# Output projection of a two-layer encoder: first column quarter in another matmul order, one weight split moved, router logits moved

## The chip, the cores and the metric

The kernel runs on one core of one Trainium2 chip. The metric is the device time of one execution in microseconds (us). Five engines run side by side with queues of their own and meet only at semaphores: PE (TensorE, matrix products), DVE (VectorE), ACT (ScalarE), POOL (GpSimd) and SP (SyncE, which here issues the large DMA transfers). PE writes its results to eight PSUM banks, called bank 0 to bank 7.

## The reference, cut to what matters

```python
for l in range(DEPTH):                      # 2 layers, 256 tokens x 1024 channels
    h = h + hybrid_mixer(rmsnorm(h, norm_mix[l]), ...)
    h = h + hierarchical_moe(rmsnorm(h, norm_ffn[l]), ...)
# end of hybrid_mixer: three attention branches are gated and summed, then projected
merged = sigmoid(ga) * (ya @ w_pa) + sigmoid(gb) * (yb @ w_pb) + sigmoid(gc) * (yc @ w_pc)
return merged @ w_o                         # w_o: 1024 x 1024
# start of hierarchical_moe: 20 router logits for each token (4 groups, 16 experts)
g_logits = xf @ wg + bg ; e_logits = xf @ we + be
```

The change touches only `merged @ w_o`, the residual add of its result into `h`, and the order in which the router logits are computed behind it.

## The kernel before, in words

Products need nearly full f32 precision, so a product of f32 matrices is made of three cheaper ones. A matrix X is split into X_hi (rounded by a copy on ACT) and X_lo = X - X_hi (a subtraction on DVE), and the product is hi*hi + lo*hi + hi*lo. For the output projection the merged activations (`m`, 1024 channels by 256 tokens, kept as eight channel chunks k = 0..7 of 128) become `m_hi` and `m_lo`, in four parts of two chunks each; `w_o` is cut into four column quarters ("out 0" to "out 3", 256 output columns each), and each quarter's weights become `w_hi`, `w_lo` in two halves (chunks 0 to 3, chunks 4 to 7). The w_hi/w_lo buffers hold two quarters, so ACT may only split quarter n+2 when PE has finished quarter n (semaphore `out_pe`).

One list, `TIMELINE`, gives the order of steps; each engine's program walks through it and writes down its own share. Each engine executes its queue strictly in that order, so a step that waits holds everything behind it. The end of the list for a layer is: the last gate unit, the last branch product (PE L1038) with its gating on DVE (L1796) and its sum into `xh` (L1803), the activation parts 2 and 3 (`m_parts`: ACT L1507 makes m_hi, DVE L1690 makes m_lo), out 0, out 1, the transposes of residual quarter 0 (PE L764), out 2, transposes of quarter 1, logit 0, out 3, and the last transposes and logits.

In each quarter PE walks token tile by token tile (tt = 0, 1: 128 tokens each), and inside a tile by channel halves: eight matmuls with w_hi (L1068: for each chunk k one with m_hi and one with m_lo), then four with w_lo (L1076). So a quarter is 2 tiles x 2 halves x 12 = 48 matmuls. Out 0 waits before every second chunk of tile 0 until that part of m_lo is there (`m_lo_v`). Both tiles of out 0 lie side by side in bank 1, and DVE adds them into `h` with one instruction of 128x512 (L1823).

On DVE the step of each unit n carries the w_lo split of unit n+2 (L1649, two instructions). So the step of the last gate unit carries the split of out 1, and it stands ahead of the gating L1796, the sum L1803 and the last two m_lo parts.

Near the end, out 3 is computed tile by tile: between the L1068 and L1076 matmuls of its last half PE computes the logits of quarter 2 (both tiles) and of quarter 3 for tile 0 (L775, each program instruction of 128x20 shows as two in the trace). Then `out_pe` is signalled, DVE adds the last tile (L1816), PE transposes it (L786), DVE copies it (L1682), PE computes the last logits (L775), and DVE starts the router chain (L1835). PE then runs 18 matmuls whose result nobody reads (L792) while DVE works out the routing.

SP loads the experts' weights (L568) behind this: place 0 of the ring is the slot of w_o quarter 0, place 1 that of quarter 1, and each is loaded once that quarter's w_lo split is done (`lo_v`); DVE's m_lo parts 2 and 3 wait for `m_hi_s`.

Of the kernel before, what the change touches and what calls it, by code (L numbers as in the profile page):

```python
# [30 lines left out]
ALU = mybir.AluOpType  # L31
# [3 lines left out]
P = 128  # L35
T = 256
TT = T // P
D = 1024
KD = D // P
# [146 lines left out]
N_UNITS = len(UNITS)  # L186
# [82 lines left out]
def build(nc, x, w_in, na_rpb, lam_q1, lam_k1, lam_q2, lam_k2, diff_subln, w_pa, w_pb, w_pc, w_o,  # L269
          norm_mix, norm_ffn, router_group_w, router_group_b, router_expert_w, router_expert_b,  # L270
          w1, w3, w2, norm_final, consts, out):
    with ExitStack() as ctx:
# [205 lines left out]
        def part_of(parts, n, half):  # L478

            at = (n % 2) * 2048 + half * 1024  # L480
            return parts[:, at:at + 1024].rearrange("p (k n) -> p k n", k=halves(n)[0])
# [259 lines left out]
        def _(pe):  # L741
# [66 lines left out]
            for l in range(DEPTH):  # L808
# [4 lines left out]
                for kind, br, n in TIMELINE:  # L813
# [200 lines left out]
                    elif kind == "ms":  # L1014
                        o = bank[7 if n % 2 == 0 else 4]
                        pe.wait_ge(S["msq_s"], l * B_HEADS + n + 1)
                        at = T - n // 2 * T
                        pe.matmul(o[:, at:at + T], msq[:, :], square[:, n % 2, :], start=True, stop=True,
                                  skip_group_check=True).then_inc(S["ms_pe"], 1)
                    elif kind == "branch":  # L1020
                        w_at = AT[{"A": "pa", "B": "pb", "C": "pc"}[br], 0]
                        kk = 2 if br == "C" else 4
                        w = ring_view(SLOT_OF[w_at], kk, D)
                        if n % 4 == 0:
                            arrived(w_at, l)
                        if n == 0:
                            pe.wait_ge(S["unit_s"], l * N_UNITS + GATE0)
                            pe.wait_ge(S["y_s"], l * 6 + 4)
                        if n == 4:
                            pe.wait_ge(S["yb_p"], l * B_HEADS + 4)  # L1030
                        if n == 8:
                            pe.wait_ge(S["y_s"], l * 6 + 6)
                        if n > 0:
                            pe.wait_ge(S["mix_v"], l * 12 + n)
                        for c2 in range(2):
                            c = 2 * (n % 4) + c2
                            for k in range(kk):
                                last = pe.matmul(bank[0][:, c2 * T:c2 * T + T], w[:, k, c * P:c * P + P],  # L1038
                                                 y_of[br][:, k, :], start=(k == 0), stop=(k == kk - 1))
                        last.then_inc(S["branch_pe"], 1)  # L1040
                    elif kind == "out":
                        u = N_UNITS + n
                        if n == 0:
                            pe.wait_ge(S["unit_s"], l * N_UNITS + N_UNITS)
                        if n == 1:
                            pe.wait_ge(S["mix_v"], l * 12 + 12)
                        if n >= 2:
                            pe.wait_ge(S["h_v"], l * 4 + n - 1)
                        for tt in range(TT):
                            o = bank[(n + 1) % 2][:, tt * 256:tt * 256 + 256]  # L1050
                            if n == 3 and tt == 1:
                                last.then_inc(S["out_first"], 1)
                                pe.wait_ge(S["h_v"], l * 4 + 3)
                                o = bank[1][:, 0:256]
                                turn_h(l, 2)
                            for half in range(2):
                                if n == 3 and tt == 1 and half == 1:
                                    turn_last(l, 0)
                                    logit(l, 1)
                                w_h, w_l = part_of(w_hi, u, half), part_of(w_lo, u, half)  # L1060
                                if tt == 0:
                                    pe.wait_ge(S["hi_s"], l * (2 * N_SPLIT) + 2 * u + half + 1)
                                for k in range(4 * half, 4 * half + 4):
                                    if n == 0 and tt == 0 and k % 2 == 0:

                                        pe.wait_ge(S["m_lo_v"], l * 4 + k // 2 + 1)
                                    for m in (m_hi3, m_lo3):
                                        pe.matmul(o, m[:, k, tt * P:tt * P + P], w_h[:, k - 4 * half, :],  # L1068
                                                  start=(k == 0 and m is m_hi3), stop=False)
                                if tt == 0:  # L1070
                                    pe.wait_ge(S["lo_v"], l * (2 * N_SPLIT) + 2 * u + half + 1)
                                if n == 3 and tt == 1 and half == 1:
                                    logit(l, 2)
                                    logit(l, 3, (0,))
                                for k in range(4 * half, 4 * half + 4):
                                    last = pe.matmul(o, m_hi3[:, k, tt * P:tt * P + P], w_l[:, k - 4 * half, :],  # L1076
                                                     start=False, stop=(k == KD - 1))
                        last.then_inc(S["out_pe"], 1)
                    elif kind == "turn_h" and n == 3:
                        turn_last(l, 1)  # L1080
                    elif kind == "turn_h" and n < 2:
                        turn_h(l, n)
                    elif kind == "logit" and n == 0:
                        logit(l, 0)
                    elif kind == "logit" and n == 3:
                        logit(l, 3, (1,))

# [518 lines left out]
        def _(dve):  # L1608
# [43 lines left out]
            for l in range(DEPTH):  # L1652
# [31 lines left out]

                for kind, br, n in TIMELINE:
                    if kind == "unit":
                        split_lo(n + 2, l)
                    elif kind == "m_parts":
                        dve.wait_ge(S["m_hi_s"], l * 4 + n + 1)
                        V.tensor_tensor(m_lo[:, 512 * n:512 * n + 512], xh[:, 512 * n:512 * n + 512],  # L1690
                                        m_hi[:, 512 * n:512 * n + 512].bitcast(F32), ALU.subtract).then_inc(S["m_lo_v"], 1)
                    elif kind == "vectors":
                        dve.wait_ge(S["small_in"], (l + 1) * N_LOADS * 16)

                        chain(V.tensor_tensor(subg, subg, cf[:, bass.ds(l * 2 + (C_LINIT + 1), 1)], ALU.mult))
                        V.tensor_tensor(lam_pr[0:DH, :], vec[:, 0:2], vec[:, 2:4], ALU.mult).then_inc(S["lam_v"], 1)

                        w = wr.rearrange("p (k e) -> p k e", e=20)
                        chain(V.tensor_tensor(w, w, bc(gain2.unsqueeze(2), [P, KD, 20]), ALU.mult))
                    elif kind == "soft" and br == "B" and n == 0:  # L1700
                        dve.wait_ge(S["lam_s"], l + 1)
                        chain(V.tensor_tensor(lam, lam_e[:, 0:1], lam_e[:, 1:2], ALU.subtract))
                        chain(V.tensor_tensor(lam, lam, cf[:, bass.ds(l * 2 + C_LINIT, 1)], ALU.add))
# [102 lines left out]
                    elif kind == "out":  # L1806
                        if n < 2:
                            split_lo(N_UNITS + n + 2, l)
                        if n == 3:
                            for tt in range(TT):  # L1810
                                if tt == 0:
                                    dve.wait_ge(S["out_first"], l + 1)
                                else:
                                    dve.wait_ge(S["out_pe"], l * 4 + 4)
                                hs = h3[:, tt, 256 * n:256 * n + 256]
                                V.scalar_tensor_tensor(hs, bank[tt][:, 0:256], 0.5, hs, ALU.mult,  # L1816
                                                       ALU.add).then_inc(S["h_v"] if tt else S["h_first"], 1)
                                if tt == 0:
                                    turned_last(0)
                            continue  # L1820
                        dve.wait_ge(S["out_pe"], l * 4 + n + 1)
                        hs = h3[:, :, 256 * n:256 * n + 256]
                        V.scalar_tensor_tensor(hs, bank[(n + 1) % 2][:, :].rearrange("p (t d) -> p t d", t=TT), 0.5, hs,  # L1823
                                               ALU.mult, ALU.add).then_inc(S["h_v"], 1)
# [237 lines left out]
```

## Time and profile before

| what | us |
|---|---|
| time of the kernel, median of 3 runs | 1104.47 (1102.85 to 1104.99) |
| profiled execution, its own time | 1103.65 |
| span of that execution | 1101.8 |
| PE busy | 1062.5 (96%) |
| DVE busy | 543.8 (49%) |
| ACT busy | 368.1 (33%) |
| POOL busy | 117.7 (11%) |

The span runs from the first to the last instruction; the execution's own time is 1.85 us longer. Busy time is the union of an engine's instructions; matmuls overlap in the pipeline (one starts every 0.12 us at 128x256 and is recorded as 0.28 us long), so PE's busy share says little on how dense its work is. "PEclk" and "granted clock" are the share of TensorE's full clock that it was given: 1.00 is 2.4 GHz, 0.50 is 1.2 GHz. Layer 0's output projection starts at 285.43 us of the span, layer 1's at 837.73 us.

### The profile page before, as it was taken

The page shows a single profiled execution, that of the slowest core. Times are in us where ns is not written, and L with a number is a line of the kernel's source. Part 1 is how long each engine was busy: PE and PEld are TensorE (multiplying, and loading weights), DVE is VectorE, ACT ScalarE, POOL GpSimd, SP SyncE. Part 2 cuts the span into 40 slices and gives each one's busy share as a digit, 9 for nine tenths or more (in the row PEclk, how much of TensorE's full clock was granted, in tenths as well). Part 3 has the DMA queues.
Part 4 walks back from the last instruction along what each step waited for, and adds up shares of the span by engine and source line. Part 5 has one row for each costly group of instructions (what it writes and reads, how often), then busy time and mean ns, then how long its engine had stood idle before and what let it go on. Part 6 is the DMA issues. An engine that isn't in the chain of part 4 may idle for free.

```text
span 1101.8 us, 17770 instructions
## 1 busy us (share of the span) xinstructions
PE 1062.5 (96%) x7173; PEld 781.7 (71%) x7185; DVE 543.8 (49%) x965; ACT 368.1 (33%) x730; POOL 117.7 (11%) x103
## 2 busy tenths in 40 slices
PE   6999999999989999999989999999999999999997
PEld 5988889999974545454569988899999745454543
DVE  4486876444445323233365868764444453232333
ACT  5475654323431111111164655543234311111112
POOL 2232330010010000000012323200100100000000
PEclk9999999999999999999999999999999999999999
DMA  9894433436686999999977543335266869999993
GB/s 308 276 310 153 149 125 110 192 115 255 256 329 281 429 426 428 427 426 427 372 252 243 168 153 129 121 134 191 99 252 254 351 278 429 428 428 426 427 426 115
DMA packets 71106, 305.79 MB, mean 278 GB/s; under 512 B 4272, under 2 KB 22800, under 8 KB 58288
## 3 DMA queue, kind: packets, MB, share of 16 engines
q1 hardware_dynamic: 69568, 302.95, 70.3%
q0 software_dynamic: 880, 0.63, 0.5%
q8 instruction: 59, 0.97, 0.4%
q10 hardware_dynamic: 576, 1.05, 0.3%
q14 instruction: 23, 0.19, 0.0%
HBM read 303.96 MB, written 3.04 MB: 279 GB/s over the span
## 4 chain that ended last, share of the span: by engine, by line
PE 84%; DVE 8%; ACT 4%; issue 3%; DMA 1%; SPq 0%; DVEq 0%; ACTq 0%
PE bank L859 29%; PE bank L1148 11%; PE bank L1215 10%; PE bank L1168 10%; PE bank L1038 6%; PE bank L1113 3%; DVE w_lo L1649 2%; PE bank L1231 2%; ACT w_hi L1337 1%; PE bank L1068 1%; PE bank L1233 1%; DVE sm L1738 1%; PE bank L929 1%; DMA ring<-in_w_in 1%; PE bank L963 1%
## 5 line engine op out<-in xcount | busy, mean ns | idle before, releaser
L1649 DVE TENSOR_TENSOR w_lo<-ring,w_hi 128x1024 fp32r<-128x1024 f32 x148 | 188.4, 1286 | 170.7 <-ACT w_hi L1337 170.4
L859 PE MATMUL bank<-xn_hi,w_hi 128*128 128x256 f32 x832 | 210.3, 290 | 0.5 <-DVE xn_lo L1670 0.5
L1337 ACT ACTIVATE w_hi<-ring 128x1024 fp32r<-128x1024 f32 x148 | 154.7, 1056 | 161.0 <-PE bank L859 142.7
L859 PE MATMUL bank<-xn_lo,w_hi 128*128 128x256 f32 x832 | 204.3, 283 | 0.0
L859 PEld LDWEIGHTS bank<-xn_hi,w_hi 128*128 128x128 f32 x832 | 159.0, 191 | 6.1 <-issue 3.3
L859 PEld LDWEIGHTS bank<-xn_lo,w_hi 128*128 128x128 f32 x832 | 159.2, 191 | 0.2
L859 PE MATMUL bank<-xn_hi,w_lo 128*128 128x256 f32 x832 | 116.8, 283 | 0.6 <-DVE w_lo L1649 0.6
L859 PEld LDWEIGHTS bank<-xn_hi,w_lo 128*128 128x128 f32 x832 | 107.3, 192 | 0.8 <-DVE w_lo L1649 0.8
L1937 DVE SCALAR_TENSOR_TENSOR y_lo<-bank,sm,y_hi 128x512 fp32r<-128x512 f32 x34 | 25.5, 749 | 99.6 <-ACT y_hi L1569 99.6
L1215 PE MATMUL bank<-ring,zone_t 128*64 128x512 f32 x320 | 71.3, 596 | 0.0
L1569 ACT ACTIVATE y_hi<-bank,sm 128x512 fp32r<-128x512 f32 x34 | 23.4, 687 | 104.1 <-PE bank L1215 101.2
L1913 DVE SCALAR_TENSOR_TENSOR zone_t<-bank,sm,zone_t 128x512 f32<-128x512 f32 (+1 forms) x17 | 12.5, 735 | 84.7 <-ACT zone_t L1545 84.7
L1931 DVE SCALAR_TENSOR_TENSOR zone_y<-bank,sm,zone_t 128x256 f32<-128x256 f32 x32 | 21.9, 684 | 62.9 <-PE bank L1148 62.9
L1550 ACT ACTIVATE zone_t<-bank 128x256 f32<-128x256 f32 x16 | 6.1, 383 | 138.5 <-PE bank L1183 138.5
L1215 PEld LDWEIGHTS bank<-ring,zone_t 128*64 128x64 f32 x320 | 21.9, 137 | 40.5 <-issue 40.2
L1468 ACT ACTIVATE zone_p<-bank,sm 128x256 f32<-128x256 f32 x64 | 29.5, 471 | 59.4 <-DVE sm L1744 34.5
L859 PE MATMUL bank<-w_hi,xn_hi 128*128 128x512 f32 (+1 forms) x128 | 47.2, 376 | 1.8 <-ACT zone_b L1437 1.3
L859 PE MATMUL bank<-w_hi,xn_lo 128*128 128x512 f32 (+1 forms) x128 | 45.6, 365 | 0.0
L1038 PE MATMUL bank<-zone_y,ring 128*128 128x256 f32 x192 | 44.1, 379 | 0.0
L1947 DVE TENSOR_TENSOR h<-bank,h 128x512 f32<-128x512 f32 x68 | 42.2, 683 | 2.6 <-PE bank L1233 0.5
L1215 PE MATMUL bank<-early,zone_t 128*64 128x512 f32 x128 | 43.4, 598 | 0.0
L1545 ACT ACTIVATE zone_t<-bank,sm 128x512 f32<-128x512 f32 (+1 forms) x17 | 11.5, 676 | 90.1 <-PE bank L1168 86.5
(295 smaller groups left out, 1853.9 us busy)
## 6 DMA issues: line engine op xcount, KB each, us to landing
ring<-in_w SPq DMA_DIRECT2D x56, 2048.0 KB, 19.4
early<-in_w SPq DMA_DIRECT2D x32, 2048.0 KB, 17.4
ring<-in_w_in SPq DMA_DIRECT2D x31, 2048.0 KB, 8.8
tenth<-in_w SPq DMA_DIRECT2D x11, 2048.0 KB, 16.1
ring<-in_w_o SPq DMA_DIRECT2D x8, 1024.0 KB, 8.4
ring<-in_w_in SPq DMA_DIRECT2D x4, 1024.0 KB, 7.1
ring<-in_w_pa SPq DMA_DIRECT2D x2, 2048.0 KB, 7.9
ring<-in_w_pb SPq DMA_DIRECT2D x2, 2048.0 KB, 8.6
```

The lines of the kernel that those rows point to most:

```text
L859: last = pe.matmul(o, lhs, rhs, start=(first and k == ks[0] and w is w_h and x_ is xn_hi3), stop=(done and low == 1 and k == ks[-1]))
L1038: last = pe.matmul(bank[0][:, c2 * T:c2 * T + T], w[:, k, c * P:c * P + P], y_of[br][:, k, :], start=(k == 0), stop=(k == kk - 1))
L1113: last = pe.matmul(bank[banks[step]][:, (c % 2) * T:(c % 2) * T + T], xh_parts[part][:, tt, c * P:c * P + P], sel[tt][:, :], start=(part = ...
L1148: last = pe.matmul(bank[5 + 2 * part][i * CAP:i * CAP + CAP, 0:T], xgT[k // 4][:, k % 4, at:at + CAP], cols, start=(k == 0), stop=(k == KD ...
L1168: last = pe.matmul(o[i * CAP:i * CAP + CAP, :], tokens[:, at:at + CAP], w[i][:, k, :], start=(k == 0), stop=(k == KD - 1))
L1215: last = pe.matmul(bank[6 + dh][i * CAP:i * CAP + CAP, :], hT[:, f, i * CAP:i * CAP + CAP], w[i][:, f, dh * 512:dh * 512 + 512], start=(f ...
L1337: nc.scalar.activation(part_of(w_hi, n, half), weights_of(n, half), ACT.Copy).then_inc(S["hi_s"], 1)
L1468: last = nc.scalar.activation(prob[:, s, tt, :], o[:, tt * T:tt * T + T], ACT.Exp, bias=bias, scale=SCALE, accum_out=acc)
L1569: nc.scalar.activation(y_hi[:, dh * 512:dh * 512 + 512], bank[6 + dh][:, :], ACT.Copy, scale=gate_of).then_inc(S["m_y_s"], 1)
L1649: V.tensor_tensor(part_of(w_lo, n, half), weights_of(n, half), part_of(w_hi, n, half).bitcast(F32), ALU.subtract).then_inc(S["lo_v"], 1)
L1937: V.scalar_tensor_tensor(y_lo[:, dh * 512:dh * 512 + 512], bank[6 + dh][:, :], gate_of, y_hi[:, dh * 512:dh * 512 + 512].bitcast(F32), ALU ...
L1947: V.tensor_tensor(hs, bank[(6 if dh else 2) + tt][:, :], hs, ALU.add).then_inc(S["m_add_v"], 1)
```

## The change

It has three parts, each done once in each of the two layers.

1. Out 0 has its own code on PE. The channel half is now the outer loop and the token tile the inner one, so that all 24 matmuls on chunks 0 to 3 come first, then the 24 on chunks 4 to 7. As two open sums then exist at a time, tile 0 stays in bank 1 and tile 1 goes to bank 7. DVE adds out 0 into `h` with two instructions of 128x256, one a bank, instead of one.
2. On DVE the w_lo split of out 1 moves from ahead of the last gating to behind the last m_lo part.
3. In out 3, only logit 2 of tile 0 stays between the L1068 and L1076 matmuls. Logit 2 of tile 1 moves behind `out_pe`, ahead of the last transposes; logit 3 of tile 0 moves behind those transposes.

```diff
@@ PE, out @@
                         if n == 0:
                             pe.wait_ge(S["unit_s"], l * N_UNITS + N_UNITS)
+                            for half in range(2):
+                                w_h, w_l = part_of(w_hi, u, half), part_of(w_lo, u, half)
+                                pe.wait_ge(S["hi_s"], l * (2 * N_SPLIT) + 2 * u + half + 1)
+                                for tt in range(TT):
+                                    o = bank[7 if tt else 1][:, 0:256]
+                                    for k in range(4 * half, 4 * half + 4):
+                                        if tt == 0 and k % 2 == 0:
+                                            pe.wait_ge(S["m_lo_v"], l * 4 + k // 2 + 1)
+                                        for m in (m_hi3, m_lo3):
+                                            pe.matmul(o, m[:, k, tt * P:tt * P + P], w_h[:, k - 4 * half, :],
+                                                      start=(k == 0 and m is m_hi3), stop=False)
...
+                            last.then_inc(S["out_pe"], 1)
+                            continue
...
                                 if n == 3 and tt == 1 and half == 1:
-                                    logit(l, 2)
-                                    logit(l, 3, (0,))
+                                    logit(l, 2, (0,))
...
                     elif kind == "turn_h" and n == 3:
+                        logit(l, 2, (1,))
                         turn_last(l, 1)
...
                     elif kind == "logit" and n == 3:
-                        logit(l, 3, (1,))
+                        logit(l, 3)
@@ DVE @@
                     if kind == "unit":
-                        split_lo(n + 2, l)
+                        if n < N_UNITS - 1:
+                            split_lo(n + 2, l)
                     elif kind == "m_parts":
...
+                        if n == 3:
+                            split_lo(N_UNITS + 1, l)
@@ DVE, out @@
                         dve.wait_ge(S["out_pe"], l * 4 + n + 1)
+                        if n == 0:
+                            for tt in range(TT):
+                                hs = h3[:, tt, 0:256]
+                                last = V.scalar_tensor_tensor(hs, bank[7 if tt else 1][:, 0:256], 0.5, hs, ALU.mult, ALU.add)
+                            last.then_inc(S["h_v"], 1)
+                            continue
```

What stands on DVE around the last gating, layer 0. L1649 is a w_lo split, L1796 the gating, L1803 the sum, L1690 an m_lo part, L1823 the add into `h`. Before:

```order
L1690 TENSOR_TENSOR m_lo<-xh,m_hi 128x512 [waits m_hi_s]
L1649 TENSOR_TENSOR w_lo<-ring,w_hi 128x1024 [waits hi_s] x2
L1796 SCALAR_TENSOR_TENSOR zone_s<-zone_s,bank 128x512 [waits unit_s,branch_pe]
L1803 TENSOR_TENSOR xh<-xh,zone_s 128x512 [waits mix_v,mix_p]
L1690 TENSOR_TENSOR m_lo<-xh,m_hi 128x512 [waits m_hi_s,sum_v]
L1690 TENSOR_TENSOR m_lo<-xh,m_hi 128x512 [waits m_hi_s]
L1649 TENSOR_TENSOR w_lo<-ring,w_hi 128x1024 [waits hi_s] x2
L1823 SCALAR_TENSOR_TENSOR h<-bank,h 128x2x256 [waits out_pe]
```

And after the change, where the same instructions have the lines L1665, L1815, L1822, L1707 and L1844:

```order
L1707 TENSOR_TENSOR m_lo<-xh,m_hi 128x512 [waits m_hi_s]
L1815 SCALAR_TENSOR_TENSOR zone_s<-zone_s,bank 128x512 [waits unit_s,branch_pe]
L1822 TENSOR_TENSOR xh<-xh,zone_s 128x512 [waits mix_v,mix_p]
L1707 TENSOR_TENSOR m_lo<-xh,m_hi 128x512 [waits m_hi_s,sum_v]
L1707 TENSOR_TENSOR m_lo<-xh,m_hi 128x512 [waits m_hi_s]
L1665 TENSOR_TENSOR w_lo<-ring,w_hi 128x1024 [waits hi_s] x4
L1844 SCALAR_TENSOR_TENSOR h<-bank,h 128x256 [waits out_pe]
L1844 SCALAR_TENSOR_TENSOR h<-bank,h 128x256
```

The two splits of out 1 left their place ahead of the gating and now stand with the two of out 2, and the add into `h` has become two.

What stands on PE at the end of out 3, from the last w_hi matmul to the first of the 18 idle ones (L792); L1076 are the w_lo matmuls, L786 the transposes, L775 the logits, where zone_y holds quarter 2 and zone_s quarter 3. Before:

```order
L1068 MATMUL bank<-w_hi,m_lo 128x256
L775 MATMUL bank<-cur,zone_y 128x20 [waits hT_in_s]
L775 MATMUL bank<-cur,zone_y 128x20 x3
L775 MATMUL bank<-cur,zone_s 128x20 [waits hT_in_v]
L775 MATMUL bank<-cur,zone_s 128x20
L1076 MATMUL bank<-w_lo,m_hi 128x256 x4
L786 MATMUL bank<-cf,h 128x128 [waits hT_in_s,h_v]
L786 MATMUL bank<-cf,h 128x128
L775 MATMUL bank<-cur,zone_s 128x20 [waits hT_in_v]
L775 MATMUL bank<-cur,zone_s 128x20
L792 MATMUL bank<-cb 128x512 x18
```

And after the change, where the w_hi and w_lo matmuls are L1084 and L1091:

```order
L1084 MATMUL bank<-w_hi,m_lo 128x256
L775 MATMUL bank<-cur,zone_y 128x20 [waits hT_in_s]
L775 MATMUL bank<-cur,zone_y 128x20
L1091 MATMUL bank<-w_lo,m_hi 128x256 x4
L775 MATMUL bank<-cur,zone_y 128x20 x2
L786 MATMUL bank<-cf,h 128x128 [waits hT_in_s,h_v]
L786 MATMUL bank<-cf,h 128x128
L775 MATMUL bank<-cur,zone_s 128x20 [waits hT_in_v]
L775 MATMUL bank<-cur,zone_s 128x20
L775 MATMUL bank<-cur,zone_s 128x20 [waits hT_in_v]
L775 MATMUL bank<-cur,zone_s 128x20
L792 MATMUL bank<-cb 128x512 x18
```

Of six logit matmuls ahead of the last four w_lo matmuls two are left; two stand behind them and two behind the transposes.

## Rows read from the trace of the kernel before

**Rows 1.** Chain that ended last, shares of the span by engine

```profile
PE 84%; DVE 8%; ACT 4%; issue 3%; DMA 1%; SPq 0%; DVEq 0%; ACTq 0%
```

**Rows 2.** PE in order of time, layer 0: start, us, instruction, [idle before <-releaser]

```profile
283.89 1.89 PE L1038 MATMUL bank<-zone_y,ring 128*128 128x256 f32 x8
285.43 0.47 PE L1068 MATMUL bank<-w_hi,m_hi 128*128 128x256 f32 x1
285.74 0.28 PE L1068 MATMUL bank<-w_hi,m_lo 128*128 128x256 f32 x1
...
286.57 0.64 PE L1076 MATMUL bank<-w_lo,m_hi 128*128 128x256 f32 x4
289.15 0.36 PE L1068 MATMUL bank<-w_hi,m_hi 128*128 128x256 f32 x1 [1.95 <-DVE m_lo L1690]
...
295.14 0.28 PE L1068 MATMUL bank<-w_hi,m_hi 128*128 128x256 f32 x1
...
300.90 0.60 PE L764 MATMUL bank<-cf,h 128*128 128x128 f32 x4
```

**Rows 3.** Stretches: length, busy PE, PEld, DVE, ACT, POOL, granted clock, DMA share, GB/s

```profile
285.43:295.30 9.87, 7.92 (x52) 7.66 (x51) 3.87 (x5) 2.84 (x5) 0.00 (x0) 0.83 0.89 342
837.73:846.12 8.39, 6.44 (x52) 6.18 (x51) 3.87 (x5) 2.84 (x5) 0.00 (x0) 1.00 0.86 334
...
290.40:293.80 3.40, 3.40 (x18) 3.40 (x17) 0.00 (x0) 0.06 (x1) 0.00 (x0) 0.50 1.01 424
```

**Rows 4.** DVE in order of time, layer 0

```profile
285.66 1.23 DVE L1649 TENSOR_TENSOR w_lo<-ring,w_hi 128x1024 fp32r<-128x1024 f32 x1 [2.07 <-ACT w_hi L1337]
286.81 0.68 DVE L1796 SCALAR_TENSOR_TENSOR zone_s<-zone_s,bank 128x512 f32<-128x512 f32 x1
287.59 0.69 DVE L1803 TENSOR_TENSOR xh<-xh,zone_s 128x512 f32<-128x512 f32 x1
288.31 1.36 DVE L1690 TENSOR_TENSOR m_lo<-xh,m_hi 128x512 fp32r<-128x512 f32 x2
296.49 2.36 DVE L1649 TENSOR_TENSOR w_lo<-ring,w_hi 128x1024 fp32r<-128x1024 f32 x2 [6.82 <-ACT w_hi L1337]
```

**Rows 5.** ACT in order of time, layer 0

```profile
285.53 0.62 ACT L1507 ACTIVATE m_hi<-xh 128x512 fp32r<-128x512 f32 x1
```

**Rows 6.** PE in order of time, end of out 3, layer 0

```profile
316.37 0.97 PE L775 MATMUL bank<-cur,zone_y 128*128 128x20 f32 x8
317.18 0.60 PE L775 MATMUL bank<-cur,zone_s 128*128 128x20 f32 x4
317.63 0.72 PE L1076 MATMUL bank<-w_lo,m_hi 128*128 128x256 f32 x4
318.87 0.44 PE L786 MATMUL bank<-cf,h 128*128 128x128 f32 x2 [0.52 <-DVE h L1816]
319.82 0.62 PE L775 MATMUL bank<-cur,zone_s 128*128 128x20 f32 x4 [0.52 <-DVE zone_s L1682]
```

**Rows 7.** DVE in order of time, the same stretch

```profile
318.39 0.42 DVE L1816 SCALAR_TENSOR_TENSOR h<-bank,h 128x256 f32<-128x256 f32 x1 [3.25 <-PE bank L1076]
...
320.56 0.38 DVE L1835 SCALAR_TENSOR_TENSOR sm<-bank,sm,cur 128x20 f32<-128x20 f32 x2 [0.20 <-PE bank L775]
```

**Rows 8.** PE in order of time, last logits of layer 1

```profile
870.63 1.05 PE L775 MATMUL bank<-cur,zone_s 128*128 128x20 f32 x4 [0.52 <-DVE zone_s L1682]
```

**Rows 9.** SP queue in order of time: expert weights into places 0 and 1

```profile
286.85 0.97 SPq L568 DMA_DIRECT2D ring<-in_w  x2
```

**Rows 10.** Stretches (columns as in rows 3): transfers behind out 0, and expert phase

```profile
289.50:314.00 24.50, 23.62 (x186) 23.32 (x185) 7.84 (x9) 12.57 (x27) 4.86 (x3) 0.93 1.02 431
340.00:525.00 185.00, 184.60 (x1120) 90.76 (x1118) 59.11 (x105) 24.02 (x54) 0.00 (x0) 1.00 1.00 426
```

**Rows 11.** PE's waits, 331 to 560 us, longest first: total us, times, longest

```profile
PE bank L1113 <- DVE zone_p L1904: 0.8, 1, 0.8
```

**Rows 12.** PE in order of time, layer 0's first expert product

```profile
331.22 0.65 PE L1168 MATMUL bank<-ring,zone_p 128*64 128x512 f32 x2
```

More of the change, by code:

```diff
@@ L1044, in _ @@
                             pe.wait_ge(S["unit_s"], l * N_UNITS + N_UNITS)
+                            for half in range(2):
[9 more added lines that the diff above has]
+                                                      start=(k == 0 and m is m_hi3), stop=False)
+                                    if tt == 0:
+                                        pe.wait_ge(S["lo_v"], l * (2 * N_SPLIT) + 2 * u + half + 1)
+                                    for k in range(4 * half, 4 * half + 4):
+                                        last = pe.matmul(o, m_hi3[:, k, tt * P:tt * P + P], w_l[:, k - 4 * half, :],
+                                                         start=False, stop=(k == KD - 1))
+                            last.then_inc(S["out_pe"], 1)
+                            continue
                         if n == 1:
@@ L1063, in _ @@
                                 for k in range(4 * half, 4 * half + 4):
-                                    if n == 0 and tt == 0 and k % 2 == 0:
-                                        pe.wait_ge(S["m_lo_v"], l * 4 + k // 2 + 1)
                                     for m in (m_hi3, m_lo3):
```

## The prediction

> **What bounds the kernel now.** I read the page's chain that ended last first: 84% of it is PE, 8% DVE, 4% ACT [rows 1]. So time is won where PE waits, runs at a lower clock, or does work that others wait for; an instruction saved on DVE or ACT counts only where PE waits for it. Then I read PE in order of time from the last branch product to the end of out 0. Its first twelve matmuls start at 285.43, the next group starts at 289.15 after 1.95 us of idleness that DVE's m_lo (L1690) ends [rows 2]. The stretches of out 0 in the two layers show the same work (52 PE records, of which some belong to neighbours) in 9.87 us in layer 0 and 8.39 us in layer 1 [rows 3]. The difference of 1.48 us is the clock: from 290.40 to 293.80 the granted clock is 0.50, that is 1.2 GHz, while layer 1's stretch has 1.00 throughout [rows 3]. It fell after PE had stood idle for m_lo.
>
> Why is m_lo late? On DVE in order of time, the second w_lo split of out 1 runs from 285.66 to 286.89, the gating L1796 starts at 286.81 in its shadow, the sum at 287.59, and both m_lo parts from 288.31 to 289.67 [rows 4]. The branch product that the gating needs ended at 283.89 + 1.89 = 285.78 [rows 2]. So the split, which PE wants only in out 1, holds the gating by about 1.0 us. The rest of the stall is PE's order: it wants chunks 4 to 7 after 12 matmuls although another 12, on tile 1 and chunks 0 to 3, are ready.
>
> Last I read the end of out 3: twelve logit records from 316.37 to 317.63, 1.26 us, stand ahead of the last four w_lo matmuls, and then PE idles twice for 0.52 us, for the add L1816 and for the copy L1682 [rows 6, 7].
>
> **Part 1 and 2, out 0.** What would it take without a stall? Out 1 starts at 295.14 and the transposes behind it at 300.90 [rows 2]: 5.76 us for 48 matmuls, 0.12 each. The first matmul of out 0 takes longer to get under way (0.31 to the next start instead of 0.12, [rows 2]), about 0.18 more, and the last ends 0.16 after its group's issue time (four L1076 take 0.64, their starts 0.48). That is 5.76 + 0.18 + 0.16 = 6.10 us from first start to `out_pe`.
>
> Does m_lo arrive in time? In the new order PE asks for part 2 after 24 matmuls, at 285.43 + 0.18 + 24 x 0.12 = 288.49, and for part 3 four matmuls later, at 288.97. On DVE the gating now starts right behind the branch product; DVE follows PE at such a place within 0.04 us (L1076 ends at 318.35, L1816 starts at 318.39, [rows 6, 7]). So: gating 285.83 to 286.51; sum 0.10 later as now, 286.61 to 287.30; ACT's m_hi for part 2 is long done (286.15, [rows 5]), part 3's runs from 287.33 to 287.96; m_lo parts from 287.33, 1.36 for both, so 288.02 and 288.69. PE starts some 0.15 after an m_lo part ends (289.00 against 289.15, [rows 2, 4]). Ready times for PE: 288.17 and 288.84, wanted at 288.49 and 288.97. The second has only 0.13 us to spare. I take no stall; the bounds are -0.05 and +0.4 a layer, since a gating that follows a branch product without a split between them isn't in this trace.
>
> So layer 0 saves 9.87 - 6.10 = 3.77 us, of which 1.48 is the clock, and layer 1 saves 8.39 - 6.10 = 2.29 us.
>
> The moved split: its two instructions now run behind the m_lo parts, from 288.69 to 288.69 + 2.36 = 291.05 (length of a pair in rows 4). PE wants the first in out 1 after eight matmuls, at 291.37 + 0.96 = 292.33; the first is there by 289.9. Behind it on DVE waits only the split of out 2, which cannot start before ACT's w_hi, itself released by `out_pe` (now 295.30, then 291.53) plus 1.1 us, so 292.7. It costs nothing; if DVE were 1.6 us later it would begin to cost. The SP queue also waits for this split: the weights into place 1 are issued with those of place 0 from 286.85 [rows 9] and would now go at 291.1. Ahead of them two expert tiles of 2 MB wait for the same DMA engines, which work at 431 GB/s without a gap from 289.5 on [rows 10]; two tiles are 4.2 MB, 9.8 us, to 299.3. So the tile comes into the line 8 us before the line is empty and its landing does not move.
>
> The add into `h` in two instructions: one of 128x256 takes 0.42 (L1816, [rows 7]), one of the same operation on 128x512 takes 0.68 (L1796, [rows 4]). The two cost 0.84 at most, and 0.76 if they overlap by the 0.08 us that a w_lo pair shows (two of 1.23 take 2.36, [rows 4]). That is 0.08 to 0.16 more; it sits on the way to the ACT work that PE's logit 0 waits for later, so I count 0.1 a layer. All that follows in outs 1 to 3 hangs on `out_pe` and moves with it. PE's writes into bank 7 instead of bank 1 change no duration that I can name: its previous reader, the last attention product's copy, is long done.
>
> **Part 3, the logits.** Of the 12 records ahead of the last w_lo matmuls, 4 stay. Eight take 317.18 - 316.37 = 0.81 and four 317.63 - 317.18 = 0.45 [rows 6], so eight leave for 0.85 us, and `out_pe` comes that much earlier. Four of them go into the 0.52 us before the transposes (they take 0.41 to issue), four into the 0.52 us before the last logits. Both fit, the first with 0.1 to spare. DVE's router chain starts 0.20 us after it could, on the last logits [rows 7], and they move with `out_pe`. So 0.85 a layer, bounded by 0.6 (each filled gap overflows by 0.1) and 0.85. That wait of 0.20 us also says that the root, which ACT and DVE make from the same add, is ready before the logits, so nothing else comes last.
>
> **Sum.** 3.77 + 2.29 - 2 x 0.1 + 2 x 0.85 = 7.56 us. The profiled execution took 1103.65 with a span of 1101.8; 1103.65 - 7.56 = 1096.1. It stood 0.82 under the median 1104.47, from which the same sum gives 1096.9. I say 1096.5.
>
> **Rivals.**
>
> *A second late wait (m_lo still binds).* If the gating starts later than I think, or part 3 waits for m_hi, PE stalls before chunk 6. For: only 0.13 us of slack. Against: every link is a measured row. At 0.4 us a layer the gain is 6.8: 1097.3.
>
> *The low clock moves instead of going.* The same 1.95 us stall cost the clock in layer 0 and not in layer 1 [rows 3], and the clock also was at half for layer 1's last logits (1.05 us instead of 0.62, [rows 6, 8]). So the fall is not set by the program alone, and it may come back at the end of out 3, where light logits and waits for DVE remain. There it costs little, since DVE's chain leads. If a low stretch of 3.4 us falls on dense matmuls instead it costs up to 1.7. The gain is then 5.9 to 6.1: 1098. The Trainium skill, "TensorE: Matmul & The Clock Gate", section "HAM oscillation — how this bites in real kernels", says that it is idle gaps clearly longer than this one that bring the array back to its slow clock; by it the stall of 1.95 us would not be the cause, the slow stretch would stay, and the sum would be 7.56 - 1.48 = 6.08, hence 1097.6. The trace speaks against that as the whole rule: the fall came 1.2 us behind that stall.
>
> *The experts' weights absorb it.* In the expert phase the DMA engines are at 1.00 of their time at 426 GB/s [rows 10]. If that feed bound the end, an earlier start of PE would only wait for it. Against: PE waits for no landing there, its longest wait is 0.8 us for DVE [rows 11], and the feed itself is started by PE's first expert product, so it moves along. If all were absorbed: 1103.6, no change.
>
> *Slower.* The place is ring place 1, whose load now waits for the moved split. Were its 2 MB to land after PE's first expert product wants them, PE would stop there, ahead of everything else. Price: each microsecond of lateness, twice. It decides from a landing after some 331.2 - 4.6 = 326.6 us, where 331.22 is that product's start now [rows 12]; by the line above it lands at 299.3 + 4.9 = 304.2. It would need 22 us, and another 3.8 a layer to eat the gain and more: 1107 say.
>
> *It does not do what it says* would show as the same 1.95 us; the order of instructions excludes it.
>
> **How the numbers follow.** Forecast as worked out (1095 to 1097.5) 0.62; m_lo still late 0.10 (1097 to 1099); clock falling elsewhere 0.17 (1097.5 to 1100); absorbed 0.07 (1101 to 1104); slower 0.03; larger gain, because layer 1's end also keeps its clock, 0.01. 0.2% is 2.2 us, about what a measurement of this kernel tells from no change, so faster means under 1102.3. Faster 0.91, same 0.06, slower 0.03. Runs of one kernel differ by 2 us here (1102.85 to 1104.99), so the range that holds 8 in 10 is 1094.0 to 1100.0.
>
> **What would show it.** Right: out 0 takes 6.1 to 6.3 us in both layers with no wait before chunk 4 and granted clock 1.00; DVE's gating starts at 285.8; twelve logit records become four ahead of the last L1091, and the waits for L1816 and L1682's successors are nearly filled. Wrong: a wait of PE on m_lo of more than 0.3 us, a half-rate stretch inside outs 0 to 3, a PE wait in out 1 on w_lo, or a wait of the first expert product on a landing. The forecast is wrong if the total gain is under 4 us or over 10.

## The result and the profile after

The changed kernel takes 1095.42 us (median of 4, 1094.91 to 1097.19) against 1104.73 for the kernel before on the same chip (1102.85 to 1105.46): a ratio of 0.9921 with a 95% interval of [0.9904, 0.9938], and 9.3 us less. Three more series (a series is a set of kernels timed on one chip beside the kernel before) gave ratios of 0.9926 [0.9912, 0.9939], 0.9929 [0.9916, 0.9943] and 0.9921 [0.9907, 0.9935]. The forecast was 1096.5, from a sum of 7.6 us.

The span of the profiled execution fell from 1101.8 to 1093.1 us. The stretches that answer to [rows 3], out 0 of layer 0 and of layer 1 in the changed kernel (length, busy PE, PEld, DVE, ACT, POOL, granted clock, DMA share, GB/s):

```profile
284.44:290.53 6.09, 6.09 (x52) 6.06 (x51) 5.01 (x6) 2.83 (x5) 0.00 (x0) 1.00 0.79 248
832.32:838.41 6.09, 6.09 (x52) 6.06 (x51) 5.01 (x6) 2.83 (x5) 0.00 (x0) 1.00 0.82 296
```

PE is busy for all of both, and both have the full clock. DVE there in order of time, which answers to [rows 4] and shows the add as well:

```profile
284.82 0.69 DVE L1815 SCALAR_TENSOR_TENSOR zone_s<-zone_s,bank 128x512 f32<-128x512 f32 x1 [4.42 <-PE bank L1038]
285.62 0.69 DVE L1822 TENSOR_TENSOR xh<-xh,zone_s 128x512 f32<-128x512 f32 x1
286.34 1.36 DVE L1707 TENSOR_TENSOR m_lo<-xh,m_hi 128x512 fp32r<-128x512 f32 x2
287.62 2.35 DVE L1665 TENSOR_TENSOR w_lo<-ring,w_hi 128x1024 fp32r<-128x1024 f32 x2
291.73 2.36 DVE L1665 TENSOR_TENSOR w_lo<-ring,w_hi 128x1024 fp32r<-128x1024 f32 x2 [1.76 <-ACT w_hi L1353]
294.01 0.75 DVE L1844 SCALAR_TENSOR_TENSOR h<-bank,h 128x256 f32<-128x256 f32 x2
```

The gating starts 0.38 us after out 0 does; it was 1.38 before (286.81 against 285.43, [rows 2, 4]). The m_lo parts are done 3.26 us after the start, and the moved split ends at 289.97, 0.4 us before out 1 begins. The end of out 3 on PE, which answers to [rows 6], where L1091 are the w_lo matmuls:

```profile
311.67 0.52 PE L775 MATMUL bank<-cur,zone_y 128*128 128x20 f32 x4
312.03 0.72 PE L1091 MATMUL bank<-w_lo,m_hi 128*128 128x256 f32 x4
312.59 0.52 PE L775 MATMUL bank<-cur,zone_y 128*128 128x20 f32 x4
313.27 0.44 PE L786 MATMUL bank<-cf,h 128*128 128x128 f32 x2 [0.16 <-DVE h L1835]
313.55 0.52 PE L775 MATMUL bank<-cur,zone_s 128*128 128x20 f32 x4
314.23 0.62 PE L775 MATMUL bank<-cur,zone_s 128*128 128x20 f32 x4 [0.16 <-DVE zone_s L1698]
```

Logits hold the last w_lo matmuls up for 0.36 us (311.67 to 312.03) instead of 1.26, and each wait of 0.52 is now 0.16.

Where the 8.7 us of span went, from starts of the same rows in the two traces (out 0's end is the end of its last w_lo matmul):

| stretch | layer | before | after | difference |
|---|---|---|---|---|
| start of span to out 0 | 0 | 285.43 | 284.44 | -0.99 |
| out 0 | 0 | 9.87 | 6.09 | -3.78 |
| end of out 0 to last logits | 0 | 24.52 | 23.70 | -0.82 |
| last logits to first expert product | 0 | 11.40 | 11.51 | +0.11 |
| experts, and layer 1 up to out 0 | 0, 1 | 506.51 | 506.58 | +0.07 |
| out 0 | 1 | 8.39 | 6.09 | -2.30 |
| end of out 0 to last logits | 1 | 24.51 | 23.71 | -0.80 |
| last logits to first expert product | 1 | 11.65 | 11.45 | -0.20 |
| experts to the end | 1 | 219.52 | 219.53 | +0.01 |

The first row isn't the change's: no instruction there differs, and over the fourteen profiled executions of this study out 0 of layer 0 began between 284.44 and 285.43, for kernels with and without the change.

### The profile page after: what moved, and what is told of

The parts are those of the page before. It is cut to its first block, busy times and chain, and to the rows that moved or that the text cites. A ratio compares the mean times of both kernels' runs of the same rounds, so it can differ in the third digit from the quotient of the medians.

```text
span 1093.1 us, 17772 instructions
## 1 busy us (share of the span) xinstructions
PE 1058.5 (97%) x7173; PEld 779.2 (71%) x7185; DVE 544.2 (50%) x967; ACT 367.8 (34%) x730; POOL 118.8 (11%) x103
## 4 chain that ended last, share of the span: by engine, by line
PE 84%; DVE 8%; ACT 4%; issue 3%; DMA 1%; SPq 0%; DVEq 0%; ACTq 0%
PE bank L859 29%; PE bank L1164 11%; PE bank L1231 10%; PE bank L1184 10%; PE bank L1038 6%; PE bank L1129 3%; DVE w_lo L1665 2%; PE bank L1247 2%; PE bank L1249 1%; ACT w_hi L1353 1%; DVE sm L1757 1%; PE bank L929 1%; PE bank L963 1%; PE bank L1084 1%; ACT zone_p L1484 1%
## 5 line engine op out<-in xcount | busy, mean ns | idle before, releaser
L1665 DVE TENSOR_TENSOR w_lo<-ring,w_hi 128x1024 fp32r<-128x1024 f32 x148 | 188.5, 1290 | 155.5 <-ACT w_hi L1353 155.4
```

The lines of the kernel that those rows point to most:

```text
L1665: V.tensor_tensor(part_of(w_lo, n, half), weights_of(n, half), part_of(w_hi, n, half).bitcast(F32), ALU.subtract).then_inc(S["lo_v"], 1)
```

## The experiments

**The changed kernel, timed in three more series.**

> The changed kernel itself, timed beside its parts. Theory (the gain is the sum of three places: stall of out 0 in both layers, half-rate stretch, logits): 7 to 9.5 us below the kernel before, out 0 at 6.1 us in both layers. Rival (a good part of the measured 9.3 us is not the change's, since layer 0's stretch ahead of out 0 was 1.0 us shorter in the profiled execution, where nothing was changed): the gain falls to 6 to 7.5 us over more rounds.

1095.71 us (1095.33 to 1096.08) against 1104.12 over 16 executions of the kernel before. The series with e7 gave 1095.66 against 1103.32, the one with e9 1095.90 against 1104.69:

> The changed kernel once more, as the measure for the variants of this series. Theory: 7 to 9.5 us below the kernel before, as in the other series; rival: under 7.

> The changed kernel beside it, as the measure on the same chip: 7.5 to 9 us below the kernel before. Rival, that the gain belongs to one chip or series: under 7.

So the gain is 7.7 to 8.8 us, and not a matter of the chip. The 1.0 us ahead of out 0 that came on top in the first pair of traces is not needed for it: in e0's profile out 0 begins at 284.87, in e7's at 285.10.

**Each part alone.** The order on PE, with the split of out 1 left ahead of the gating:

```diff
# against the changed kernel
-                        if n < N_UNITS - 1:
-                            split_lo(n + 2, l)
+                        split_lo(n + 2, l)
...
-                        if n == 3:
-                            split_lo(N_UNITS + 1, l)
# and the three logit lines as in the kernel before
```

> Only part 1: out 0 by channel halves, tiles in two banks, two adds; the split of out 1 stays ahead of the gating and the logits stay. Theory (the two causes of the stall overlap): m_lo part 2 comes at the same moment as before, 3.6 us after out 0 begins, and PE now wants it after 24 matmuls, 3.06 us in; a stall of about 0.66 and another of 0.2 ahead of chunk 6, so out 0 takes 6.9 to 7.0 us; against 8.39 that is 1.4 a layer, and the half-rate stretch of layer 0 (1.5) goes with most of the idleness: gain 2.8 to 4.3. Rival (the order alone is enough, the moved split gives nothing): out 0 at 6.1 to 6.3 us, gain 6 us.

The moved split, with PE as in the kernel before (the two DVE edits above the other way round):

> Only the moved split of part 2, with PE in the old order. Theory: m_lo part 2 is ready 1.0 us earlier, so the idleness of 1.95 falls to about 1.0 and out 0 takes 7.4 us; gain 1.0 a layer, 2.0, plus 1.5 if the half-rate stretch doesn't come: 2.0 to 3.5. Rival (moving the split is what removes the stall): out 0 at 6.1 to 6.4 us and a gain of 6.

Stretches of out 0 in the two layers, first of the kernel with the order alone:

```profile
284.83:291.78 6.95, 6.44 (x52) 6.18 (x51) 3.87 (x5) 2.84 (x5) 0.00 (x0) 1.00 0.77 252
834.58:841.53 6.95, 6.44 (x52) 6.18 (x51) 3.87 (x5) 2.83 (x5) 0.00 (x0) 1.00 0.81 302
```

then of the kernel with the moved split alone:

```profile
284.61:292.02 7.41, 6.44 (x52) 6.18 (x51) 5.00 (x6) 2.83 (x5) 0.00 (x0) 1.00 0.83 310
834.41:841.82 7.41, 6.44 (x52) 6.18 (x51) 5.00 (x6) 2.84 (x5) 0.00 (x0) 1.00 0.86 318
```

And PE's own waits, first in the kernel with the order alone, over 284 to 300 us:

```profile
PE bank L1055 <- DVE m_lo L1706: 0.5, 1, 0.5
```

then in the kernel with the moved split alone:

```profile
PE bank L1068 <- DVE m_lo L1691: 1.0, 1, 1.0
```

6.95 was expected as 6.9 to 7.0, and 7.41 as 7.4. Against 8.39 at full clock the order gives 1.44, the split 0.98, both together 2.30. They almost add, since each takes its own piece of one wait: the order moves the moment at which m_lo is wanted, the split the moment at which it comes. Both rivals, that one of the two does it all, fall. In time the kernels took 1099.32 (ratio 0.9964 [0.9951, 0.9978]) and 1100.37 (0.9971 [0.9961, 0.9980]): 4.8 and 3.7 us below 1104.12 by the medians (4.0 and 3.2 by the ratios), more than the 2.9 and 2.0 that the stretches give. That surplus is taken up below.

**The logits alone.** The kernel before with the logit edits:

> Only part 3, the logits in the waits. Theory: out_pe of quarter 3 comes 0.85 to 0.9 us earlier in each layer and all behind it moves along; gain 1.7 to 1.8 us. The stall of out 0 stays at 1.95. Rival (the moved logits delay the transposes or the last logits by as much as they save): under 0.5 us. Since 1.8 us is 0.16%, a null by time isn't against the theory; the distance from the last L1068 to L1835 decides.

1102.36 us, ratio 0.9980 [0.9967, 0.9993]: 1.8 us. From the end of out 0 to the last logits it takes 23.63 us in both layers, against 24.52 and 24.51. The stall is as it was, and in this execution it is out 0 of layer 1 that meets a half-rate stretch, not that of layer 0. Out 0 of the two layers, and PE in layer 1 behind the stall:

```profile
284.88:293.27 8.39, 6.44 (x52) 6.18 (x51) 3.87 (x5) 2.84 (x5) 0.00 (x0) 1.00 0.88 326
836.26:846.10 9.84, 7.89 (x52) 7.70 (x51) 3.87 (x5) 2.84 (x5) 0.00 (x0) 0.83 0.90 346
...
839.99 0.41 PE L1068 MATMUL bank<-w_hi,m_hi 128*128 128x256 f32 x1 [1.95 <-DVE m_lo L1690]
```

The second window ends 0.07 us behind out 0 (its last w_lo matmul ends at 846.03), so out 0 took 9.77 there, 1.38 more than at full clock; in layer 0 of the kernel before it was 1.48. So the clock can fall behind the stall in one layer or the other, in one execution and not in the next. The same execution has a second stretch at 0.50, from 324.7 to 328.1 us, far behind the stall, on the matmuls that gather each expert's tokens in layer 0: from the last logits to the first expert product it takes 12.89 us there, against 11.40 in the kernel before.

**The stall filled instead of removed.**

```diff
                                if tt == 0:
                                    pe.wait_ge(S["hi_s"], ...)
+                                if n == 0 and tt == 0 and half == 1:
+                                    keep_running(bank[4], 7)
```

> The kernel before with 7 matmuls that nobody reads (128x512 bf16, 0.21 us each, into bank 4) put into PE's wait for m_lo in out 0; nothing gets shorter by it. Theory (the half-rate stretch of layer 0 comes from the stall): out 0 takes 8.3 to 8.7 us in both layers with a granted clock of 1.00; the time falls by up to 1.5 us where the kernel before has the stretch. Rival (the half-rate stretch comes whatever PE does there): a stretch at 0.50 still lies in layer 0's out phase and nothing is gained.

Out 0 of the two layers, with PE busy but not a bit earlier:

```profile
285.36:293.75 8.39, 8.00 (x58) 6.78 (x58) 3.87 (x5) 2.85 (x5) 0.00 (x0) 1.00 0.87 332
836.25:844.64 8.39, 7.99 (x58) 6.78 (x58) 3.87 (x5) 2.85 (x5) 0.00 (x0) 1.00 0.84 314
```

Both at full clock and 8.39. The time is 1102.30 (11 executions) against 1103.32 (15), ratio 0.9989 [0.9980, 0.9998]. That is a small gain, its interval just clear of 1, with nothing made shorter. The mean granted clock says it more plainly: nine of its eleven executions had 0.997 or 0.998 and two 0.994 (1103.31 and 1104.00 us), while all fifteen of the kernel before had 0.993 to 0.996. So with the stall filled half-rate stretches still come, but less often.

How much of the change's gain is this? The executions of the kernel before in e0's series, each with its mean granted clock over the span:

| mean granted clock | executions | mean time |
|---|---|---|
| 0.993 | 7 | 1105.05 |
| 0.994 | 3 | 1104.06 |
| 0.995 | 3 | 1103.53 |
| 0.996 | 2 | 1103.28 |
| 0.997 | 1 | 1101.36 |

The executions of the changed kernel had 0.997 to 0.999 in all but two of 19. Part of such a mean costs nothing: in all fourteen traces the clock is at 0.50 again for the last 1.7 to 4.5 us of the span, behind PE's last matmul, which takes 0.001 to 0.002 off. The rest of the profiled execution's 0.996 is two stretches of 3.4 us, the one in out 0 of layer 0 and one from 870.6 to 874.0, on layer 1's last logits and idle matmuls; at 0.993 there must be three or more. So at least seven of the sixteen ran at half rate for longer than the profiled execution shows.

The parts that the stretches measure at full clock, 2 x 2.30, 0.82 and 0.80, sum to 6.2 us. One pair of profiles shows that sum without the clock: e4's (the stall filled, nothing shorter) and the changed kernel's in the same series (e7) have no half-rate stretch ahead of that last one, and took 1101.94 and 1095.66 us, 6.3 apart, of which 0.3 lies ahead of layer 0's out 0. The medians of that series are 7.7 apart, so there about 1.4 us are the clock's. The three later series gained 7.7 to 8.8; that all of the 1.5 to 2.6 us above 6.2 is what the clock gives back is inferred from this pair and from the table. The surplus of the order and of the split alone would be of the same kind (it is counted in each, so the three parts' gains, 4.8 + 3.7 + 1.8 = 10.3, sum to more than the whole).

**Two more moves.** PE still waited 0.95 us before logit 0. Logit 0 moves into out 3:

```diff
+                                if n == 3 and tt == 0 and half == 1:
+                                    logit(l, 0)
...
-                    elif kind == "logit" and n == 0:
-                        logit(l, 0)
```

> The changed kernel, with logit 0 (8 records, 0.9 us) moved from ahead of out 3 to between the two halves of out 3's tile 0, since PE idles 0.95 us there for ACT's copy of the transposed quarter 0. Theory (PE's queue order is all that makes it wait): the wait goes, out 3 starts some 1.9 us earlier, ends 0.95 us earlier, 1.9 us gained over both layers against the changed kernel. Rival (ACT's queue, busy with squares, copies and roundings, is the bound behind it): another wait of 0.5 to 1 us for ACT or DVE appears in out 3 and the gain is under 0.5.

PE around it in the changed kernel:

```profile
302.32 0.60 PE L764 MATMUL bank<-cf,h 128*128 128x128 f32 x4
303.87 1.07 PE L775 MATMUL bank<-cur,zone_y 128*128 128x20 f32 x8 [0.95 <-ACT zone_y L1537]
304.78 0.36 PE L1084 MATMUL bank<-w_hi,m_hi 128*128 128x256 f32 x1
```

and with logit 0 moved:

```profile
302.45 0.60 PE L764 MATMUL bank<-cf,h 128*128 128x128 f32 x4
302.80 0.36 PE L1086 MATMUL bank<-w_hi,m_hi 128*128 128x256 f32 x1
...
304.32 0.97 PE L775 MATMUL bank<-cur,zone_y 128*128 128x20 f32 x8
```

The wait is gone and no other takes its place. The last logits come 28.58 us after out 0 begins, instead of 29.79: 1.21 a layer, where 0.95 was expected. 1092.94 us against 1095.66 for the changed kernel in the same series.

All logits of quarter 2 behind `out_pe`:

```diff
-                                if n == 3 and tt == 1 and half == 1:
-                                    logit(l, 2, (0,))
...
-                        logit(l, 2, (1,))
+                        logit(l, 2)
```

> The changed kernel, with all logits of quarter 2 behind out_pe, none ahead of it: 8 records, 0.81 us to issue, in a gap of 0.52. Theory (a gap takes only what fits): out_pe comes 0.36 us earlier and the transposes come 0.3 to 0.4 later after it, so layer and time stay within 0.1 us of the changed kernel a layer. Rival (the end is bound by the add and the squares on ACT and not by PE's transposes): 0.36 us a layer faster.

Here my theory fell. The end of out 3 on PE, and DVE's add:

```profile
312.00 0.64 PE L1089 MATMUL bank<-w_lo,m_hi 128*128 128x256 f32 x4
312.49 0.97 PE L775 MATMUL bank<-cur,zone_y 128*128 128x20 f32 x8
313.30 0.42 PE L786 MATMUL bank<-cf,h 128*128 128x128 f32 x2
313.55 0.52 PE L775 MATMUL bank<-cur,zone_s 128*128 128x20 f32 x4
...
312.68 0.42 DVE L1833 SCALAR_TENSOR_TENSOR h<-bank,h 128x256 f32<-128x256 f32 x1 [1.91 <-PE bank L1089]
```

Eight records take 0.81 us from 312.49, and the transposes follow at once, 0.20 after DVE's add ends (312.68 + 0.42 = 313.10) instead of 0.06. So 0.14 is lost there of 0.36. But the four w_lo matmuls take 0.64 instead of 0.72 with no narrow product ahead of them, and so most of it comes back: the last logits come 0.34 a layer earlier, 1094.67 us. The rival's number is right, though not its reason, that the transposes don't matter. The wait of 0.52 was never the size of the hole. The profile counts idleness from the end of the last matmul, but four w_lo matmuls are issued in 0.48 us and recorded as 0.64, so PE could issue again 0.16 us before that end; the hole was 0.68 (0.16 + 0.52). The same holds for e5: four transposes are recorded as 0.60 us and issued in 0.35 (302.45 to 302.80), so the wait of 0.95 was a hole of 1.2 between issues (302.32 + 0.35 to 303.87).

Both together:

> The changed kernel with both moves: logit 0 between the halves of out 3's tile 0, and all of logit 2 behind out_pe. Theory (the two save at different places, measured as 1.21 and 0.34 us a layer from the start of out 0 to the last logits): the last logits start 28.25 us after out 0 does, instead of 29.79; 3.1 us less than the changed kernel in time. Rival (the earlier end of out 3 runs into ACT's queue, which has the copies and squares to do): over 28.5 us and under 2.5 us gained.

The last logits come 28.25 us after out 0 begins in both layers, as expected. The time in two series is 1093.54 (ratio 0.9899 [0.9884, 0.9914]) and 1092.12 (0.9896 [0.9879, 0.9912]); the median of the nine executions is 1092.44, 3.3 us under the changed kernel's 1095.71 over its 19; beside the changed kernel in its own series (e9) it is 2.4, under the 3.1 expected. It beats both kernels. Three of the nine, though, took 1094.2 to 1094.3, all with a granted clock of 0.997. One of them is the profiled one, and it has a stretch at 0.50 from 321.3 to 324.7 us, on layer 0's gathers:

```profile
321.51 0.63 PE L1127 MATMUL bank<-sel,xh_lo 128*128 128x256 f32 x2
```

From the last logits to the first expert product it takes 13.01 us there, against 11.51 in e11's profile, which has no such stretch.

**Where the half-rate stretches lie now.** The profiled execution of the changed kernel in e9 took 1098.41 us and has two. Stretches behind the routing of layer 0 and of layer 1:

```profile
322.60:326.00 3.40, 3.40 (x19) 3.40 (x18) 1.21 (x2) 0.00 (x0) 0.00 (x0) 0.53 0.64 270
872.10:875.50 3.40, 3.40 (x18) 3.40 (x18) 1.39 (x2) 0.00 (x0) 0.00 (x0) 0.52 0.56 241
```

PE in order of time ahead of the first of them and in it; L792 are the idle matmuls, L1108 the first routing product, L1129 the gathers, the last row behind the stretch:

```profile
318.18 0.81 PE L792 MATMUL bank<-cb 128*128 128x512 bf16 x3
320.33 0.18 PE L1108 MATMUL bank<-asg,cb 128*128 128x16 bf16 x1 [1.34 <-DVE asg L1893]
...
321.97 0.51 PE L1129 MATMUL bank<-sel,xh_hi 128*128 128x256 f32 x2 [0.48 <-DVE sel L1911]
322.31 0.57 PE L1129 MATMUL bank<-sel,xh_lo 128*128 128x256 f32 x2
322.68 0.63 PE L1129 MATMUL bank<-sel,xh_hi 128*128 128x256 f32 x2
...
326.20 0.40 PE L1129 MATMUL bank<-sel,xh_lo 128*128 128x256 f32 x2
```

After 1.34 and 0.48 us of idleness and 16-column products, a pair of gathers takes 0.63 instead of 0.40. From the start of out 0 to the first expert product it is 42.80 and 42.74 us there, and 41.30 and 41.25 in e0's profile, at 1095.33 us: 1.5 a layer. Waits of this size (1.33 and 0.48) stand there in the first profile of the changed kernel too, without a stretch, and e3 met a stretch on these gathers with out 0 as before; so it doesn't need the change. I filled the longer wait too:

```diff
-                keep_running(bank[0], 18)
+                keep_running(bank[0], 23)
```

> The kernel with both moves, and 23 instead of 18 idle matmuls (128x512 bf16, 0.21 us each) while DVE works out the routing, so that PE's wait of 1.3 us for it shrinks to 0.2. Nothing that is computed changes. Theory (the spread between executions is the half-rate stretch that falls on the gathers and first expert products after this thin wait, 1.5 us each): no stretch there, all executions near the fastest of the kernel with both moves, median 0.5 to 1.5 us lower. Rival (the stretch is set by other gaps, or the added matmuls run at half rate themselves and then hold the routing products): median the same or higher.

> The kernel with both moves once more, as the measure on the same chip. Theory: 1092.4 to 1094.3 as before, its slower executions with a granted clock of 0.997 and its faster ones with 0.998 or 0.999; rival: no relation of time to clock.

The wait of 1.34 shrank to 0.27 us. The five executions took 1091.82 to 1092.65 (median 1092.24, ratio 0.9892 [0.9876, 0.9907]), granted clock 0.998 or 0.999; beside it the version without the fill had 1091.84 to 1094.16, median 1092.12, with one of five at 1094.16 and 0.997. The medians are the same. Whether the fill keeps the half-rate stretch away stays open: if three of nine is their rate, five without one is a chance of one in seven or eight. The fastest executions, 1091.82 and 1091.84, are the same too.

## Why the prediction came true, and where it did not

**The stall.** The links held. Gating 0.03 us after the branch product, sum 0.11 behind it, m_lo parts in 1.36; out 0 at 6.09 in both layers against 6.10. The tight place was as tight as said: the second m_lo part ends at 287.70, and chunk 6 is issued at 287.97, without a wait. 3.78 and 2.30 us against 3.77 and 2.29. The margin ahead of chunk 6 is only about 0.1 us once the usual 0.15 for a release is taken off.

**The moved split and the add.** No engine waits for the split, the expert weights are in time (PE's longest wait in the expert phase is 0.8 us for DVE as before). The two adds take 0.75; the one of before took 0.69, so 0.06 where I counted 0.1.

**The logits.** `out_pe` came 0.90 earlier (1.26 to 0.36) where I had 0.85. From the end of out 0 to the last logits 0.82 and 0.80 were saved; with the longer add taken off the forecast was 0.75. My words that the first gap takes its four records "with 0.1 to spare" undersized it: 0.68 less 0.41 leaves nearly 0.3, and e6 used it.

**The clock: the step that failed.** I counted one half-rate stretch, the one that the profiled execution shows in out 0 of layer 0, at 1.48, and gave 0.01 to the case that more comes back. In e7's series that was about right (1.4); in the others the gain left for the clock is larger, 2.2 us in e0's and 2.6 in e9's. The sum was made from one execution at a granted clock of 0.996, and 13 of the 16 in e0's series ran at 0.993 to 0.995. By that account this is the main part of the difference between the forecast 7.6 and the measured 7.7 to 9.3; the rest is 0.14, as the parts at full clock gave 6.22 us and not 6.08. So the forecast time of 1096.5 was 0.6 to 1.1 too high. In the first pair of profiles little of the clock's surplus shows, the 0.20 of layer 1's routing stretch; that pair's surplus is for the most part the 1.0 us ahead of out 0, which nothing changed. For e7's series the pair of e4 and e7 separates the clock from the rest; for the others its share is what is left over, and is not shown apart.

**The rivals.** "The low clock moves instead of going" was given 0.17 and held in part, in some executions. In e1 it fell where I had placed it, on the last logits and the idle matmuls of both layers, and cost little: from the last logits to the first expert product 11.67 us, against 11.39 and 11.40 in e2, which has no stretch. In the changed kernel (e9) it fell on the gathers, dense work, and cost 1.5 a layer. That it moved there because the stall is gone is not shown, since e3 met one there with the stall in place. By the rule that I cited from the Trainium skill ("TensorE: Matmul & The Clock Gate", section "HAM oscillation — how this bites in real kernels"), a stall of 1.95 us should not bring the slow clock about. Here the runs disagree: stretches at 0.50 follow that stall in layer 0 of one trace and in layer 1 of another (e3), and filling it alone gained 1.0 us (e4). A wait of 1.34 and one of 0.48 with narrow products between them also preceded one. The same page of the Trainium skill says in "Part 1: The HAM clock gate" that the number of matmuls that one kernel runs at the slow clock as it starts differs from run to run. These runs show the same of stretches in the middle of a kernel: e0's profile of the changed kernel has none there, e9's has two.

m_lo still late: no. Absorbed by the experts' weights: no; the experts and what follows take 506.58 and 219.53 us after, 506.51 and 219.52 before. Slower by a late weight tile: no.

## What to carry to other kernels

A stall has two ends: when the consumer asks and when the producer delivers. Work them out as two times from the rows, and move each by reordering work that is ready; here each gave its own share (1.44 and 0.98 alone, 2.30 together).

Small products that nothing needs yet belong behind the signal that others wait for, and the hole into which they fit is the printed wait plus the time by which the record of the matmul before it outlasts its issue (here 0.16 us for a 128x256 matmul, 0.25 for a transpose).

Before taking a half-rate stretch from a single trace, look at the mean granted clock of every execution: the profiled one may be among the better ones (and 0.001 to 0.002 of such a mean can be the half clock behind the last matmul, which costs nothing). And a wait of one or two microseconds may cost as much again in clock.

## What the runs showed of the hardware that I had not expected

- A half-rate stretch such as that from 290.40 to 293.80 [rows 3] costs 1.4 to 1.5 us where it falls on dense matmuls (layer 0 before, both layers in e3 and e9, layer 0 in e8), against 0.3 us where it falls on the last logits and idle matmuls (both layers in e1; layer 1 before, 11.65 against 11.40 us).
- The same program met them in one execution and not in another: the changed kernel at 1095.3 us without one in its two layers, at 1098.4 with two.
- PE's printed idle time starts at the end of the last matmul, 0.16 us after the next one could have been issued behind a 128x256 matmul and 0.25 behind a transpose. The wait of 0.52 us behind the w_lo matmuls was a hole of 0.68, and the wait of 0.95 us gave back 1.21.
